# Gate decays of a transformer trunk: four tiles in one stationary operand, off-diagonal tiles from one product and a scalar per row

## The chip, the cores and the metric

The kernel runs on one core of one Trainium2 chip. The metric is the device time of one execution in microseconds, the median over the runs. A core has TensorE (PE in the profile, with its weight loads apart as PEld), VectorE (DVE), ScalarE (ACT), GpSimd (POOL) and SyncE (SP, which here only issues DMAs). The engines run side by side and wait for each other through semaphores.

## The reference, cut to what matters

The program is one layer of a streaming-encoder trunk over 512 tokens of width 1024: a token mixer with two branches (eight heads of attention with forget gates, and four heads of an mLSTM), cross-attention over 256 memory rows, and an MLP of width 4096, all in float32. The change concerns one small piece of the mixer. Both branches add a decay to their logits, which comes from running sums of the log forget gates:

```
c = cumsum(log_sigmoid(fpre))                       # per head, along the tokens
logits = q.k + c[query] - c[key]                    # attention with forget gates
Dlog   = bcum[query] - bcum[key] + ig[key]          # mLSTM; ig is its input gate
```

A softmax over the keys doesn't change if something that depends on the query alone is added to a row. So the kernel needs, for each block of 128 queries and each block of 128 keys up to it, one row of 128 numbers per head: a sum of log forget gates counted from the key, plus the input gate of the key for the mLSTM heads. Twelve such rows (eight heads and four) make one decay tile.

## The kernel before, in words

All the large products are float32 products made of three float32r products (high and low parts), written as 128 x 128 stationary tiles against up to 512 moving columns. They are cut into "halves" of 12 matmuls (line 1486, `half`), which run in one long order that `make_steps` writes out: a list of steps that every engine goes through, each taking its own share of a step. Small pieces of work, the decay among them, are put between the halves at fixed places. The weights come in by DMA (SP, `stage`), ScalarE makes the high part (line 783 through `copy`, in `high_weights`), VectorE the low part (lines 1079 and 1075, `low_weights`), and a ring of twelve slabs holds them for TensorE.

Around the change the order of steps is: four halves of `fox_k` with the take of their results (ScalarE line 783 to `fk_hi`, VectorE line 1159 to `fk_lo`), then the step `("decay", 0)` (line 241: four halves ahead of `conv_q`), then three more halves of `fox_k` with one take, then `("pair_scores", 0)`, the first step that reads `decay`.

The step "decay" has these parts.

- `forget` and `enter`, [128 tokens, 4 blocks, 12 heads] each, hold minus the log forget gates and the input gates. VectorE makes them in the step `gate_turn` (lines 1330 and 1332), long before. POOL sets `enter` to zero at the start (line 722), among the constants that `s_const` counts.
- TensorE, `decays` (line 1549): for each query block i and key block j up to i (ten tiles) it makes a [12, 128] tile in PSUM bank 2 + i. The stationary operand is `enter[:, j, :]` against the identity (line 1556, ten products), then `forget[:, u, :]` for each block u from j on against one of three constant 128 x 128 matrices, `upto`, `beyond` or `minus1` (line 1559, fourteen products). Each of the 24 products has 12 stationary and 128 moving columns, in plain float32. A plain float32 product leaves two records of a weight load and two of a matmul in the trace. Then come running sums for the mLSTM in bank 6: four products `upto` x `forget[:, i, :]` (line 1562) and ten with `upto` or `ones` (line 1565), with 128 stationary and 12 moving columns.
- ScalarE (line 967, recorded as 783): when a bank is done (`s_rows`), one copy to `decay[0:12]` for each query block, four in all, of 128, 256, 384 and 512 columns.
- VectorE (line 1336): four subtractions of the same widths make the low part in `decay[32:44]`, then one copy of 64 partitions x 1280 columns to the other half of the partitions (line 1341), then `c_tile` and `c_all` from bank 6 once `s_sums` is there (lines 1343 and 1345).
- TensorE, `pair_scores` (line 1570): for t = 0 it waits for `s_dlow`, that is for the copy of line 1341, and then reads `decay` as a moving operand (line 1585).

Of the kernel before, what the change touches and what calls it, by code (L numbers as in the profile page):

```python
# [5 lines left out]
F32 = mybir.dt.float32  # L6
# [7 lines left out]
P = 128  # L14
# [33 lines left out]
N_ML = ML_HEADS * NT  # L48
N_X = X_HEADS * NT
X0 = N_ML  # L50
KB = 1024
ALIGN = 512

# [339 lines left out]
def trunk(nc, x, mem, norm_mix, norm_xattn, norm_mem, norm_mlp, w_in, b_fox_f, b_mlstm_i, b_mlstm_f,  # L393
# [6 lines left out]
    with ExitStack() as ctx:  # L400
# [3 lines left out]
        def sb(name, shape, dt=F32):  # L404
            return ctx.enter_context(nc.sbuf_tensor(name, shape, dt))
# [16 lines left out]
        gate16 = sb("gate16", [P, NT, 16])  # L422
        w16_both = sb("w16_both", [P, KT, 48], F32R)
        soft16 = sb("soft16", [P, 3, NT, rows])
        forget = sb("forget", [P, NT, rows])
        enter = sb("enter", [P, NT, rows])
        c_tile = sb("c_tile", [P, NT, rows])
        c_all = sb("c_all", [P, NT, rows])
        stat = sb("stat", [P, 2, 8])
# [50 lines left out]
        beyond = at("beyond", 87, [P, P])  # L480
        minus1 = at("minus1", 87.5, [P, P])
        ones = at("ones", 88, [P, P])

        x_tok = at("x_tok", 24, [P, NT, DM])
        scaled = at("scaled", 72, [P, 2, DM])
# [51 lines left out]

        s_gabs, s_gexp, s_gln, s_forget = sem("s_gabs"), sem("s_gexp"), sem("s_gln"), sem("s_forget")

        s_rows, s_dhigh, s_dlow, s_sums = sem("s_rows"), sem("s_dhigh"), sem("s_dlow"), sem("s_sums")  # L540

        s_qhigh = sem("s_qhigh")
# [65 lines left out]

        def decay_at(i):
            return P * i * (i + 1) // 2  # L610

        n_norm = 3 * NT + 2

# [85 lines left out]
        def _(pool):  # L699
# [20 lines left out]
            fill(pool.memset(decay[:].bitcast(F32), 0.0))  # L720
            fill(pool.memset(conv_u[:], 0.0))
            fill(pool.memset(enter[:], 0.0))
            fill(pool.memset(w16_both[:].bitcast(F32), 0.0))
            pool.wait_ge(s_const, n)
            fill(pool.affine_select(out=ident_b[:], in_=ident_b[:], compare_op=ALU.not_equal, fill=1.0, base=0,
# [55 lines left out]
        def _(act):  # L781
# [142 lines left out]
            for step, n in steps:  # L924
# [38 lines left out]
                    act.wait_ge(s_gexp, 1)  # L963
                    act.activation(soft16[:, 2], soft16[:, 1], ACT.Ln, bias=1.0).then_inc(s_gln, 1)
                elif step == "decay":
                    for i in range(NT):
                        act.wait_ge(s_rows, i + 1)
                        copy(decay[0:rows, decay_at(i):decay_at(i + 1)], bank[2 + i][0:rows, 0:P * (i + 1)])\
                            .then_inc(s_dhigh, 1)
                elif step == "pair_exp":  # L970
                    keys = P * (n % NT + 1)
                    act.wait_ge(s_fpeak, n + 1)
                    if n >= 2:
                        act.wait_ge(s_fturn, n - 1)
                    for d in range(2):
                        act.activation((prob, prob_b)[n % 2][:, d, 0:keys], bank[2 + d][:, 0:keys], ACT.Exp,
                                       bias=peak[:, d:d + 1],
                                       accum_out=pair_total[:, n % 2, d:d + 1]).then_inc(s_fexp, 1)
                elif step == "pair_turned":
                    keys = P * (n % NT + 1)  # L980
                    act.wait_ge(s_fturn, n + 1)
                    if n >= 1:
                        act.wait_ge(s_fvalue, n)
                    copy(prob_t[:, :, 0:keys], two[2][:, :, 0:keys]).then_inc(s_fpt, 1)
                elif step == "probs" and n < X0:
                    _, _, keys = task(n)
                    act.wait_ge(s_peak, n + 1)
                    if n >= 1:
                        act.wait_ge(s_prob, n)
                    act.activation(dwt[:, 0:keys], bank[2 + n % 2][:, 0:keys], ACT.Exp,  # L990
                                   bias=ml_m[:, n % 2, 1:2]).then_inc(s_exp, 1)
                elif step == "probs":
                    act.wait_ge(s_peak, n + 1)
                    if n - X0 >= 2:
                        act.wait_ge(s_pturn, n - 1)
                    act.activation(x_prob[:, n % 2, :], bank[2 + n % 2][:, 0:MEM], ACT.Exp,
                                   bias=peak[:, n % 2:n % 2 + 1], accum_out=total[:, n % 2:n % 2 + 1])\
                        .then_inc(s_exp, 1)
                elif step == "turned" and n < X0:
                    _, _, keys = task(n)  # L1000
                    act.wait_ge(s_pturn, n + 1)
                    if n >= 2:
                        act.wait_ge(s_value, n - 1)
                    else:
                        act.wait_ge(s_fvalue, N_FOX)
                    copy(prob_t[:, n % 2, 0:keys], bank[4][:, 0:keys]).then_inc(s_pt, 1)
                elif step == "turned":
                    h, i = (n - X0) // NT, n % NT
                    act.wait_ge(s_pturn, n + 1)
                    copy(x_prob_t[:, h, :, P * i:P * i + P],  # L1010
                         bank[4 + n % 2][:, 0:MEM].rearrange("p (k t) -> p k t", k=2)).then_inc(s_pt, 1)
                elif step == "fox_split":
                    act.wait_ge(s_fvalue, NT * (n + 1))
                    copy(yf_hi[:, n, :], bank[6 + n % 2][:]).then_inc(s_yfh, 1)
                elif step == "ml_quotient":
                    act.wait_ge(s_prob, NT * (n + 1))
                    if n > 0:
                        act.wait_ge(s_hm, n)
                    act.activation(ml_stat[:, 0, :], ml_top[:, n, :], ACT.Exp, scale=-1.0).then_inc(s_emt, 1)
                elif step == "ml_split":  # L1020
                    act.wait_ge(s_mgate, n + 1)
                    act.activation(ym_hi[:, n, :], ml_h2[:], ACT.Copy, scale=ml_gain[:, n:n + 1]).then_inc(s_ymh, 1)
                elif step == "merge_split":
                    if n == 0:
                        unit_done(act, "gate_ml1")
                    act.wait_ge(s_merged, n + 1)
                    act.activation(act1_hi[:, n, :], gate_f[:, n, :], ACT.Copy, scale=0.5).then_inc(s_merh, 1)
                elif step == "x_split":
                    for d in range(2):
                        act.wait_ge(s_xv, 2 * n + d + 1)  # L1030
                        copy(act2_hi[:, 2 * n + d, :], x_bank(n, d)[:]).then_inc(s_oh, 1)
# [3 lines left out]
        def _(dve):  # L1035
# [243 lines left out]
            for step, n in steps:  # L1279
# [40 lines left out]
                elif step == "gate_turn":  # L1320
# [6 lines left out]

                    dve.wait_ge(s_gln, 1)
                    link(dve.tensor_scalar(soft16[:, 1], f, -1.0, 0.0, ALU.mult, ALU.max))
                    link(dve.tensor_tensor(forget[:], soft16[:, 1], soft16[:, 2], ALU.add))  # L1330
                    dve.wait_ge(s_const, N_CONST)
                    dve.tensor_copy(enter[:, :, FOX_HEADS:rows], gate16[:, :, rows:16]).then_inc(s_forget, 1)
                elif step == "decay":
                    for i in range(NT):
                        dve.wait_ge(s_dhigh, i + 1)
                        dve.tensor_tensor(decay[32:32 + rows, decay_at(i):decay_at(i + 1)],
                                          bank[2 + i][0:rows, 0:P * (i + 1)],
                                          decay[0:rows, decay_at(i):decay_at(i + 1)].bitcast(F32),
                                          ALU.subtract).then_inc(s_dlow, 1)
                    dve.wait_ge(s_dlow, NT)  # L1340
                    dve.tensor_copy(decay[64:P, :], decay[0:64, :].bitcast(F32)).then_inc(s_dlow, 1)
                    dve.wait_ge(s_sums, 1)
                    link(dve.tensor_scalar(c_tile[:], bank[6][:, 0:NT * rows].rearrange("p (i g) -> p i g", i=NT),
# [88 lines left out]
        def _(pe):  # L1432
# [116 lines left out]
            def decays():  # L1549


                pe.wait_ge(s_forget, 1)
                for i in range(NT):
                    for j in range(i + 1):
                        dst = bank[2 + i][0:rows, P * j:P * j + P]
                        pe.matmul(dst, enter[:, j, :], ident[:], start=True, stop=False)
                        for u in range(j, max(i, j + 1)):
                            m = upto if j == i else beyond if u == j else minus1
                            ins = pe.matmul(dst, forget[:, u, :], m[:], start=False, stop=(u == max(i, j + 1) - 1))
                    ins.then_inc(s_rows, 1)  # L1560
                for i in range(NT):
                    pe.matmul(bank[6][:, rows * i:rows * i + rows], upto[:], forget[:, i, :], start=True, stop=True)
                for i in range(NT):
                    for u in range(i + 1):
                        ins = pe.matmul(bank[6][:, 64 + rows * i:64 + rows * i + rows],
                                        (upto if u == i else ones)[:], forget[:, u, :],
                                        start=(u == 0), stop=(u == i))
                ins.then_inc(s_sums, 1)

            def pair_scores(t):  # L1570
# [1 line left out]
                keys, tok = P * (i + 1), slice(P * i, P * i + P)  # L1572
                cols = slice(decay_at(i), decay_at(i) + keys)
                if t == 0:
                    pe.wait_ge(s_dlow, NT + 1)
                if i == 0:
                    taken(pe, GROUP0[UNIT["fox_k"]] + p)
                if t >= 1:
# [161 lines left out]


N_SMALL = 6
N_CONST = 22
N_IDENT = 3


# [23 lines left out]
```

## Time and profile before

| | |
|---|---|
| runs | 948.34, 948.37 and 949.97 us, median 948.37 |
| span of the profiled execution, first to last instruction | 946.1 us, 2.27 below the median; the page gives no other time of this execution |
| TensorE busy | 932.7 us, 99% of the span |
| VectorE, ScalarE busy | 550.7 us (58%), 426.8 us (45%) |
| POOL busy | 15.0 us |
| DMA | 92.10 MB, mean 97 GB/s |

How to read it: the span is what the instructions cover, and the device time of a run lies some two microseconds above it. The busy share of an engine says little alone; what sets the end is told by the chain of work that ended last, followed back from the last instruction.

### The profile page before, as it was taken

The numbers are of one execution on the slowest core, as the hardware profiler recorded it, in microseconds if no ns is written. First come the engines' busy times: TensorE is split into PE (matmuls) and PEld (weight loads), VectorE is DVE, ScalarE is ACT, GpSimd is POOL, SyncE is SP. The second block draws the span as 40 slices with busy tenths as digits, with TensorE's granted clock in tenths as the row PEclk, the third lists the DMA queues.
The fourth block names the chain that finished last, engine by engine and source line by source line (L and its number), as shares of the span: only waits on it lengthen the run. The fifth ranks groups of instructions, "written<-read, shape, count | busy, mean of one in ns | idle before, by whom it ended". The sixth has DMA issues, their size and how long they took to land.

```text
span 946.1 us, 12002 instructions
## 1 busy us (share of the span) xinstructions
PE 932.7 (99%) x4668; PEld 761.4 (80%) x4668; DVE 550.7 (58%) x988; ACT 426.8 (45%) x738; POOL 15.0 (2%) x39
## 2 busy tenths in 40 slices
PE   7999999999999999999999999999999999999997
PEld 5878777777777888889988778998888888888886
DVE  5532776343556763778333534668847876885543
ACT  5541566444433333344434533366446445634523
POOL 4000000000000000000000000000000000000000
PEclk9999999999999999999999999999999999999999
DMA  7311221122111272343521242120541261063202
GB/s 271 127 39 59 89 90 46 45 89 89 45 45 45 89 267 79 118 137 96 194 90 43 94 175 90 45 90 0 175 136 45 89 223 44 1 210 102 89 1 89
DMA packets 44687, 92.10 MB, mean 97 GB/s; under 512 B 1764, under 2 KB 1864, under 8 KB 44632
## 3 DMA queue, kind: packets, MB, share of 16 engines
q1 hardware_dynamic: 43048, 86.02, 27.0%
q0 software_dynamic: 1568, 5.32, 1.6%
q8 instruction: 37, 0.61, 0.3%
q14 instruction: 18, 0.15, 0.0%
q10 hardware_dynamic: 16, 0.00, 0.0%
HBM read 89.24 MB, written 2.10 MB: 97 GB/s over the span
## 4 chain that ended last, share of the span: by engine, by line
PE 94%; DVE 2%; ACT 2%; DMA 1%; issue 0%; SPq 0%; ACTq 0%; DVEq 0%
PE bank L1486 70%; PE bank L1517 12%; PE bank L1642 1%; PE bank L1691 1%; PE bank L1585 1%; PE bank L1612 1%; PE bank L1597 1%; PE bank L1530 1%; PE bank L1629 1%; DMA stage<-in_w_in 1%; PE bank L1669 1%; PE bank L1656 1%; ACT w_hi L783 1%; PE bank L1630 0%; DVE w_lo L1079 0%
## 5 line engine op out<-in xcount | busy, mean ns | idle before, releaser
L1486 PE MATMUL bank<-act_hi,w_hi 128*128 128x512 f32 (+1 forms) x640 | 247.8, 387 | 0.1
L1486 PE MATMUL bank<-act_hi,w_lo 128*128 128x512 f32 (+1 forms) x640 | 242.8, 379 | 0.0
L1486 PE MATMUL bank<-act_lo,w_hi 128*128 128x512 f32 (+1 forms) x640 | 242.4, 379 | 0.0
L1075 DVE TENSOR_TENSOR w_lo<-stage,w_hi 128x1024 fp32r<-128x1024 f32 x130 | 153.2, 1221 | 67.3 <-ACT w_hi L783 67.0
L783 ACT ACTIVATE w_hi<-stage 128x1024 fp32r<-128x1024 f32 x130 | 130.1, 1051 | 90.2 <-PE bank L1486 31.7
L1486 PEld LDWEIGHTS bank<-act_hi,w_lo 128*128 128x128 f32 x640 | 120.4, 188 | 23.2
L1486 PEld LDWEIGHTS bank<-act_hi,w_hi 128*128 128x128 f32 x640 | 120.6, 188 | 21.8 <-DVE w_lo L1075 0.6
L1486 PEld LDWEIGHTS bank<-act_lo,w_hi 128*128 128x128 f32 x640 | 120.6, 188 | 21.5
L1486 PE MATMUL bank<-w_hi,act_hi 128*128 128x512 f32 (+1 forms) x264 | 103.0, 390 | 4.4 <-DVE w_lo L1079 2.2
L1486 PE MATMUL bank<-w_hi,act_lo 128*128 128x512 f32 (+1 forms) x264 | 101.2, 383 | 0.0
L1486 PE MATMUL bank<-w_lo,act_hi 128*128 128x512 f32 (+1 forms) x264 | 101.1, 383 | 0.0
L1079 DVE SCALAR_TENSOR_TENSOR w_lo<-stage,gain_col,w_hi 128x512 fp32r<-128x512 f32 x88 | 60.4, 747 | 27.1 <-ACT w_hi L783 27.1
L1486 PEld LDWEIGHTS bank<-w_hi,act_hi 128*128 128x128 f32 x264 | 49.6, 188 | 15.5 <-issue 3.7
L783 ACT ACTIVATE w_hi<-stage,gain_col 128x512 fp32r<-128x512 f32 x88 | 56.3, 713 | 3.3 <-PE bank L1486 2.5
L1486 PEld LDWEIGHTS bank<-w_hi,act_lo 128*128 128x128 f32 x264 | 49.6, 188 | 9.8
L1486 PEld LDWEIGHTS bank<-w_lo,act_hi 128*128 128x128 f32 x264 | 49.7, 188 | 9.4 <-issue 0.2
L1207 DVE TENSOR_TENSOR act_lo<-ff,act_hi 128x512 fp32r<-128x512 f32 (+1 forms) x32 | 18.9, 592 | 60.1 <-ACT act_hi L783 60.0
L853 ACT ACTIVATE ff<-bank 128x512 f32<-128x512 f32 x32 | 19.0, 594 | 49.0 <-PE bank L1486 49.0
L1517 PE MATMUL bank<-w_hi,act_hi 128*128 128x512 f32 x96 | 37.3, 389 | 0.0
L1517 PE MATMUL bank<-w_lo,act_hi 128*128 128x512 f32 x96 | 37.3, 389 | 0.0
L1517 PE MATMUL bank<-w_hi,ff_lo 128*128 128x512 f32 x96 | 37.3, 389 | 0.0
L783 ACT ACTIVATE act_hi<-bank 128x512 fp32r<-128x512 f32 x32 | 17.6, 596 | 34.9 <-PE bank L1530 29.5
(284 smaller groups left out, 1300.1 us busy)
## 6 DMA issues: line engine op xcount, KB each, us to landing
stage<-in_w_in SPq DMA_DIRECT2D x20, 1024.0 KB, 5.0
stage<-in_w_mlp_in SPq DMA_DIRECT2D x16, 1024.0 KB, 5.2
stage<-in_w_mlp_out SPq DMA_DIRECT2D x16, 1024.0 KB, 5.6
stage<-in_w_xkv SPq DMA_DIRECT2D x8, 1024.0 KB, 5.0
stage<-in_w_mix_out SPq DMA_DIRECT2D x4, 1024.0 KB, 5.0
stage<-in_w_xq SPq DMA_DIRECT2D x4, 1024.0 KB, 5.1
stage<-in_w_xo SPq DMA_DIRECT2D x4, 1024.0 KB, 5.0
x_tok<-in_x SPq DMA_DIRECT2D x4, 512.0 KB, 7.9
```

The costliest lines, as they stand in the source:

```text
L783: return act.activation(dst, src, ACT.Copy, **k)
L853: act.activation(ff[:, t, :], b[:], ACT.Relu).then_inc(free, 1)
L1075: dve.tensor_tensor(w_lo[:, r:r + 2, :], stage_pair(pair), w_hi[:, r:r + 2, :].bitcast(F32), ALU.subtract).then_inc(s_low, 1)
L1079: ins = dve.scalar_tensor_tensor(w_lo[:, r + d, :], stage_pair(pair)[:, d, :], gain_of(pair, d), w_hi[:, r + d, :].bitcast(F32), ALU.mult, ...
L1207: dve.tensor_tensor(act2_lo[:, t, toks], ff[:, t, toks], act2_hi[:, t, toks].bitcast(F32), ALU.subtract).then_inc(s_al, 1)
L1486: ins = pe.matmul(dst, still[q], moving[q], start=(k == 0 and q == 0), stop=(k == nk - 1 and q == 2))
L1517: ins = pe.matmul(dst, s, w[:, slab % RING, :], start=(u == 0 and g == 0), stop=(u == 3 and g == 2))
L1530: ins = pe.transpose(bank[2 + 2 * (n % 2) + b][:, P * q:P * q + P], scaled[:, n % 2, P * k:P * k + P], ident[:])
L1585: pe.matmul(bank[2 + d][:, 0:keys], still, moving, start=(q == 0), stop=False)
L1597: ins = pe.transpose(bank[4 + d][:, P * j:P * j + P], (prob, prob_b)[t % 2][:, d, P * j:P * j + P], ident[:])
L1612: ins = pe.matmul(bank[6 + p % 2][r:r + FOX_HD, P * i:P * i + P], fox_v[:, j, col:col + FOX_HD], prob_t[:, d, P * j:P * j + P], start=(j = ...
L1629: pe.matmul(bank[5][:, 0:keys], ml_q[:, h, P * i:P * i + P], ml_k[:, h, 0:keys], start=True, stop=True)
```

## The change

What it does, by engine:

- `forget` becomes [128, 6, 32] and `enter` [128, 4, 32], cleared by POOL at the start, so that four blocks of 32 columns (12 used) are one stationary operand of 128 columns. Both move to another place in the same memory.
- TensorE: bank 3 gets, for the four key blocks at once (32 partitions each), `enter` against the identity plus `forget` against `beyond`; bank 2 the same with `upto` for the tiles on the diagonal. Two small products in bank 4, with 2 and 1 moving columns, give the sums of one and of two further blocks as one number per row. The running sums in bank 6 become one product with 48 moving columns and four with 48, 36, 24 and 12.
- VectorE first copies the numbers of bank 4 to `late`, and then makes the tiles one and two blocks further from the diagonal by adding that number to the row (two tensor_scalar from PSUM to PSUM, 64 x 128 and 32 x 128).
- ScalarE copies ten tiles of [12, 128] in place of four wider pieces, the six off the diagonal first, and VectorE subtracts ten times. The copy of line 1341 and the work on `c_tile` and `c_all` stay.

```diff
+DECAY_TILES = [(i, j) for i in range(NT) for j in range(i)] + [(i, i) for i in range(NT)]
...
-        forget = sb("forget", [P, NT, rows])
-        enter = sb("enter", [P, NT, rows])
+        late = sb("late", [P, 2])
...
+        forget = at("forget", 88.5, [P, NT + 2, 32])
+        enter = at("enter", 89.5, [P, NT, 32])
...
+        def decay_tile(i, j):
+            return decay[:, decay_at(i) + P * j:decay_at(i) + P * j + P]
+
+        def decay_sums(i, j):
+
+            r, q = (i, 0) if i == j else (j, i - 1 - j)
+            return bank[2 if i == j else 3][32 * r:32 * r + rows, P * q:P * q + P]
...
+            fill(pool.memset(forget[:], 0.0))
...
                 elif step == "decay":
-                    for i in range(NT):
-                        act.wait_ge(s_rows, i + 1)
-                        copy(decay[0:rows, decay_at(i):decay_at(i + 1)], bank[2 + i][0:rows, 0:P * (i + 1)])\
-                            .then_inc(s_dhigh, 1)
+                    for i, j in DECAY_TILES:
+                        if i == j:
+                            act.wait_ge(s_rows, 2)
+                        else:
+                            act.wait_ge(s_late, 2)
+                        copy(decay_tile(i, j)[0:rows, :], decay_sums(i, j)).then_inc(s_dhigh, 1)
...
-                    link(dve.tensor_tensor(forget[:], soft16[:, 1], soft16[:, 2], ALU.add))
                     dve.wait_ge(s_const, N_CONST)
+                    link(dve.tensor_tensor(forget[:, 0:NT, 0:rows], soft16[:, 1], soft16[:, 2], ALU.add))
...
                 elif step == "decay":
-                    for i in range(NT):
-                        dve.wait_ge(s_dhigh, i + 1)
-                        dve.tensor_tensor(decay[32:32 + rows, decay_at(i):decay_at(i + 1)],
-                                          bank[2 + i][0:rows, 0:P * (i + 1)],
-                                          decay[0:rows, decay_at(i):decay_at(i + 1)].bitcast(F32),
-                                          ALU.subtract).then_inc(s_dlow, 1)
-                    dve.wait_ge(s_dlow, NT)
+                    dve.wait_ge(s_rows, 1)
+                    link(dve.tensor_copy(late[:], bank[4][:, 0:2]))
+                    dve.tensor_scalar(bank[3][0:64, P:2 * P], bank[3][0:64, 0:P], late[0:64, 0:1], None, ALU.add)\
+                       .then_inc(s_late, 1)
+                    dve.tensor_scalar(bank[3][0:32, 2 * P:3 * P], bank[3][0:32, 0:P], late[0:32, 1:2], None, ALU.add)\
+                       .then_inc(s_late, 1)
+                    for i, j in DECAY_TILES:
+                        dve.wait_ge(s_dhigh, len(DECAY_TILES) - (NT if i > j else 0))
+                        dve.tensor_tensor(decay_tile(i, j)[32:32 + rows, :], decay_sums(i, j),
+                                          decay_tile(i, j)[0:rows, :].bitcast(F32), ALU.subtract).then_inc(s_dlow, 1)
+                    dve.wait_ge(s_dlow, len(DECAY_TILES))
                     dve.tensor_copy(decay[64:P, :], decay[0:64, :].bitcast(F32)).then_inc(s_dlow, 1)
...
-                for i in range(NT):
-                    for j in range(i + 1):
-                        dst = bank[2 + i][0:rows, P * j:P * j + P]
-                        pe.matmul(dst, enter[:, j, :], ident[:], start=True, stop=False)
-                        for u in range(j, max(i, j + 1)):
-                            m = upto if j == i else beyond if u == j else minus1
-                            ins = pe.matmul(dst, forget[:, u, :], m[:], start=False, stop=(u == max(i, j + 1) - 1))
+                gates_in = enter[:].rearrange("p i r -> p (i r)")
+                from_tile = [forget[:, u:u + NT, :].rearrange("p i r -> p (i r)") for u in range(3)]
+                for b, m in ((3, beyond), (2, upto)):
+                    dst = bank[b][:, 0:P]
+                    pe.matmul(dst, gates_in, ident[:], start=True, stop=False)
+                    ins = pe.matmul(dst, from_tile[0], m[:], start=False, stop=True)
+                    if b == 3:
+                        pe.matmul(bank[4][:, 0:2], from_tile[1], minus1[:, 0:2], start=True, stop=False)
+                        ins = pe.matmul(bank[4][:, 1:2], from_tile[2], minus1[:, 0:1], start=False, stop=True)
                     ins.then_inc(s_rows, 1)
-                for i in range(NT):
-                    pe.matmul(bank[6][:, rows * i:rows * i + rows], upto[:], forget[:, i, :], start=True, stop=True)
-                for i in range(NT):
-                    for u in range(i + 1):
-                        ins = pe.matmul(bank[6][:, 64 + rows * i:64 + rows * i + rows],
-                                        (upto if u == i else ones)[:], forget[:, u, :],
-                                        start=(u == 0), stop=(u == i))
+                pe.matmul(bank[6][:, 0:NT * rows], upto[:], forget[:, 0:NT, 0:rows], start=True, stop=True)
+                for u in range(NT):
+                    ins = pe.matmul(bank[6][:, 64 + rows * u:64 + NT * rows], (ones if u else upto)[:],
+                                    forget[:, 0:NT - u, 0:rows], start=(u == 0), stop=(u == NT - 1))
                 ins.then_inc(s_sums, 1)
```

The last wait of `pair_scores` and the count of constants follow (`s_dlow` 11, `N_CONST` 23).

## Rows read from the trace of the kernel before

**Rows 1.** The page: span, TensorE's busy time, its granted clock in 40 slices

```profile
span 946.1 us, 12002 instructions
...
PE 932.7 (99%) x4668; PEld 761.4 (80%) x4668; DVE 550.7 (58%) x988; ACT 426.8 (45%) x738; POOL 15.0 (2%) x39
...
PEclk9999999999999999999999999999999999999999
```

**Rows 2.** The page: the chain that ended last, share of the span by engine

```profile
PE 94%; DVE 2%; ACT 2%; DMA 1%; issue 0%; SPq 0%; ACTq 0%; DVEq 0%
```

**Rows 3.** Windows: busy us of each engine, then clock, DMA share, GB/s

```profile
76.70:85.30 8.60, 8.60 (x78) 7.64 (x78) 3.43 (x6) 2.25 (x5) 0.00 (x0) 1.00 0.00 0
85.30:93.50 8.20, 8.20 (x37) 6.50 (x38) 1.10 (x3) 1.88 (x2) 0.00 (x0) 1.00 0.00 0
93.50:130.00 36.50, 36.50 (x211) 28.46 (x211) 25.17 (x44) 21.13 (x47) 0.00 (x0) 1.00 0.19 59
```

**Rows 4.** The chain that ended last in order of time: start us, us, what

```profile
76.72 0.32 PE bank L1556 x2
77.04 0.22 PE bank L1559 x2
...
82.06 0.99 PE bank L1562 x8
83.05 2.23 PE bank L1565 x20
85.28 8.28 PE bank L1486 x36
93.57 0.59 PE bank L1585 x8
```

**Rows 5.** Instructions by tile: ns min/median/max, first and last start us, shapes

```profile
L1556 PEld LDWEIGHTS bank<-ident,enter x20: 88/93/93, 76.6 to 81.5; 128*12 128x12 f32 x20
L1556 PE MATMUL bank<-ident,enter x20: 272/273/279, 76.7 to 81.6; 128*12 128x128 f32 x20
...
L1565 PEld LDWEIGHTS bank<-forget,ones x12: 192/192/192, 83.1 to 84.8; 128*128 128x128 f32 x12
```

**Rows 6.** The chain in order of time, mLSTM values, 128 stationary and 128 moving columns

```profile
306.72 0.46 PE bank L1669 x2
...
317.33 0.89 PE bank L1669 x8
```

**Rows 7.** Timeline of ScalarE: start us, us, what, idle before and releaser

```profile
76.76 0.60 ACT L783 ACTIVATE fk_hi<-bank 128x512 fp32r<-128x512 f32 x1 [4.84 <-PE bank L1486]
77.29 0.27 ACT L783 ACTIVATE decay<-bank 12x128 fp32r<-12x128 f32 x1
...
82.10 0.59 ACT L783 ACTIVATE decay<-bank 12x512 fp32r<-12x512 f32 x1 [1.92 <-PE bank L1559]
90.89 0.60 ACT L783 ACTIVATE fk_hi<-bank 128x512 fp32r<-128x512 f32 x1 [8.20 <-PE bank L1486]
```

**Rows 8.** Timeline of VectorE: start us, us, what, idle before and releaser

```profile
63.42 0.17 DVE L1332 COPY enter<-gate 128x16 f32<-128x16 f32 x1
...
77.39 0.69 DVE L1159 TENSOR_TENSOR fk_lo<-bank,fk_hi 128x512 fp32r<-128x512 f32 x1 [4.75 <-ACT fk_hi L783]
78.11 0.28 DVE L1336 TENSOR_TENSOR decay<-bank,decay 12x128 fp32r<-12x128 f32 x1
...
83.43 0.82 DVE L1341 CAST decay<-decay 64x1280 fp32r<-64x1280 f32 x1
85.32 0.21 DVE L1343 TENSOR_SCALAR c_tile<-bank 128x48 f32<-128x48 f32 x1 [1.07 <-PE bank L1565]
...
91.58 0.69 DVE L1159 TENSOR_TENSOR fk_lo<-bank,fk_hi 128x512 fp32r<-128x512 f32 x1 [5.81 <-ACT fk_hi L783]
```

**Rows 9.** Timeline of POOL at the start

```profile
4.45 0.13 POOL L722 MEMSET enter<- 128x48 f32 x1
```

**Rows 10.** Timeline of TensorE at the start: warm-up products, 128 stationary, 128 moving columns

```profile
1.06 2.93 PE L1698 MATMUL bank<-ones 128*128 128x128 f32 x12 [1.06 <-POOL ones L707]
```

More of the change, by code:

```diff
@@ L538, in trunk @@
         s_gabs, s_gexp, s_gln, s_forget = sem("s_gabs"), sem("s_gexp"), sem("s_gln"), sem("s_forget")
+        s_late = sem("s_late")
         s_rows, s_dhigh, s_dlow, s_sums = sem("s_rows"), sem("s_dhigh"), sem("s_dlow"), sem("s_sums")
@@ L1574, in pair_scores @@
                 if t == 0:
-                    pe.wait_ge(s_dlow, NT + 1)
+                    pe.wait_ge(s_dlow, len(DECAY_TILES) + 1)
                 if i == 0:
@@ L1742 @@
 N_SMALL = 6
-N_CONST = 22
+N_CONST = 23
 N_IDENT = 3
```

## The prediction

> **What bounds the kernel now.** I read the page first: TensorE is busy for 932.7 of 946.1 us, and its granted clock stands at the top digit in all 40 slices, that is at 2.4 GHz [rows 1]. The chain that ended last is TensorE for 94% [rows 2]. So time taken from TensorE's own queue counts in full, if nothing else then makes TensorE wait. Whether that holds is read from the place of the change, in three windows: the decay step itself, the three halves behind it, and the stretch where attention begins. TensorE is busy through all three (8.60 of 8.60, 8.20 of 8.20 and 36.50 of 36.50 us), while VectorE has 3.43, 1.10 and 25.17 us of work and ScalarE 2.25, 1.88 and 21.13 us, and in the first two windows the DMA queues move nothing [rows 3]. The reader should see here that only TensorE is short of time, and that the transfers for what comes next have already landed.
>
> The chain in order of time then gives the stretch itself: the first decay product starts at 76.72 us, the next half of `fox_k` at 85.28, so the step costs TensorE 8.56 us; three halves follow without a gap (8.28 us), and `pair_scores` starts at 93.57 [rows 4].
>
> **TensorE's part, before.** From 76.72 to 82.06 there are 24 products with 12 stationary and 128 moving columns: 5.34 us, that is 0.10 for getting started (the first row is 0.32 long, the second 0.22) and 24 x 0.218. Each leaves two records, hence the x2. The four products of line 1562 take 0.99 and the ten of line 1565 take 2.23 us, 0.223 each, though they stream only 12 columns [rows 4]. Why so much for so little is seen in the loads: loading 128 stationary columns takes 192 ns a record, against 93 ns for 12 columns [rows 5]. A product therefore costs about 0.22 us whichever of the two operands is the wide one.
>
> **TensorE's part, after.** Eleven products are left: four with 128 stationary and 128 moving columns, two with 2 and 1 moving columns, five with 12 to 48. What both wide operands cost together isn't in the old decay step, but it is in the mLSTM values: four such products take 0.89 us, 0.2225 each, so load and stream overlap [rows 6]. For the other seven I take the 0.223 of line 1565; fewer moving columns can't go below it, since the load is what counts there, and 48 are still well under 128. Sum: 0.10 + 11 x 0.2225 = 2.55 us. TensorE saves 8.56 - 2.55 = **6.01 us**.
>
> The bounds: the upper end of the price is a product whose load is hidden by nothing, 0.46 us, as the one at 306.72 that starts after a wait [rows 6]; eleven of them are 5.06 us, which leaves a saving of 3.5. That is far, and I don't take it, since the four in a row are the nearer case. The lower end would be that a stationary operand used twice running (`upto`, `ones`) isn't loaded again, three loads or 0.67 us less. Before, `ones` is also used up to three times running and all 12 of its load records are there [rows 5], so I exclude that.
>
> A rule speaks for the upper end. The Trainium skill, TensorE: Matmul & The Clock Gate, Part 3, says that weight loads overlap running matmuls only where they go to another row group; all the stationary operands here fill all rows. By that rule the sum would be the 5.06 us. The trace disagrees, with 0.89 us for four such products in a row.
>
> **The chain on ScalarE and VectorE.** It grows from 9 to 24 instructions, and TensorE's cover for it shrinks, so this is where the gain could be lost. `pair_scores` will want `decay` at 76.72 + 2.55 + 8.28 = 87.55 us. In time of the old trace:
> - Bank 3 and bank 4 are done after four products, at about 77.7. VectorE is then still on `fk_lo` until 78.08 (77.39 + 0.69) [rows 8]; it starts at 78.1.
> - Copy to `late`: 0.17 by the 128 x 16 copy [rows 8]; two tensor_scalar of 128 columns in PSUM, a form that the trace doesn't show: 0.28 each by the subtraction of 12 x 128 at 78.11 [rows 8], and at most 0.69, what 512 columns cost. With 0.1 for waits: 78.9; at most 79.7.
> - ScalarE, idle since the take of `fk_hi`, makes ten copies of 12 x 128. The row gives 0.27 for one [rows 7]: 2.7, until 81.6.
> - VectorE's six first subtractions (0.28 each) run beside the last copies, the four others end at 82.8. The copy of line 1341 adds 0.82: 83.6. `c_tile` and its like, 0.21 each [rows 8], until 84.1; TensorE's sums for them are ready at 79.3.
>
> So `decay` is ready 3.9 us before it is wanted. With nothing overlapped, ten copies then ten subtractions, and the dear tensor_scalar, it is 79.7 + 2.7 + 2.8 + 0.8 = 86.0, still 1.5 us early. I cost the chain at nothing: the three halves hide it. If they didn't, each instruction beyond would cost its 0.27.
>
> Behind it in the queues: the take of `fox_k` on ScalarE (at 90.89 before [rows 7], at 84.9 after) and on VectorE (91.58 [rows 8], 85.6 after). ScalarE is free from 81.6 and VectorE from 84.1, so neither is late, and from there on both engines wait for TensorE again. All that follows hangs on TensorE's progress and moves with it. The weight slabs of the three halves were split before the step, the stages behind them are loaded (no DMA in 17 us [rows 3]), so no transfer has to be faster. No issue of a DMA moves, on SP's or POOL's queue.
>
> **Small edits.** POOL clears 192 and 128 columns instead of 48, which cost 0.13 us at 4.45 [rows 9]; by that price not over 0.8 us more for 320. The arrays are first written at 63 us [rows 8], so this costs nothing. The earlier wait for `s_const` on VectorE was fulfilled long ago, too. The wider rows of `forget` don't alter its 48 written elements per partition.
>
> **Sum.** 946.1 - 6.0 = 940.1 us for the span; the median of the runs stands 2.27 above the span, so 948.37 - 6.01 = **942.4 us**. The slowest of the three runs before is 1.6 us above the median. About 0.2%, or 1.9 us, is what a measurement of this kernel can tell from no change.
>
> **Rivals.**
> - *The loads lie bare.* Each new product costs 0.46 us, as worked out above: saving 3.5, 944.9 us. For it: none of the shown 128-column products is as short as those with 1 and 2 moving columns. Against: the 0.2225 of lines 1669 and 1565.
> - *The decay comes late.* If single tiles on partitions 32, 64 and 96 and PSUM-to-PSUM work cost 0.45 us each instead of 0.27, and nothing overlaps, the chain is 78.1 + 22 x 0.45 + 0.82 + 0.1 = 88.9, TensorE waits 1.4 us and 943.8 us results. Against: the 1.5 us left even without overlap.
> - *The gain is given back.* A later wait that no row here ties to TensorE takes up over 4.1 us of the 6.0: around 947.5 us. Against: the whole stretch 93.5 to 130 has TensorE busy without a gap [rows 3], with the others idle for a third of it.
> - *The clock falls.* After the change seven of eleven products stream almost nothing. If the granted clock drops to 1.2 GHz over the step and the three halves behind it, these 2.55 + 8.28 us double: 942.4 + 10.8 = 953.2 us. It decides from about 6 us of work at the lower level on; there the whole saving is gone. What the lower level costs is seen in the warm-up, 12 records in 2.93 us, 0.24 a record [rows 10] against 0.11 for such records in rows 6. Against: 3.2 us of products with 12 moving columns ran before with a clock of 1.00 [rows 3, 4], and this stretch is now shorter.
> - *It doesn't do what it says.* TensorE might load the same number of operands in another way; the diff has eleven matmul calls against 38, so I give this nothing apart from the chances above.
>
> **How the numbers follow.** The forecast has 0.84 (941.2 to 943.6, which is the sum with the scatter of the runs), bare loads 0.05, late decay 0.03, given back 0.04, the clock 0.04. The range from 941.2 to 945.0 holds the first three. Faster by over 0.2%: 0.84 + 0.05 + 0.03 = 0.92; within 0.2%: 0.04; slower: 0.04.
>
> **What would show it.** In the profile after, the decay step of TensorE should be 2.5 to 2.6 us long, with 22 records, eight of them at 0.11 for the full tiles; `pair_scores` should start at 87.5 to 87.6, with no wait before it; line 1341's copy should end near 83.6 or earlier; and every later start should be 6.0 us earlier, up to a span of 940.1. The prediction is wrong if TensorE idles ahead of `pair_scores`, if the step takes 3.5 us or more, or if the clock of this stretch isn't 1.00.

## The result, and the profile after

The changed kernel takes 940.85 us in the median of five runs (940.62 to 940.90), the kernel before 948.34 (947.04 to 949.97, five runs): a ratio of 0.9919 with a 95% interval of 0.9908 to 0.9931. That is 7.5 us less, where 6.0 were forecast, and it lies 0.35 below 941.2, the lower end of the range. The profiled execution took 940.86 us with a span of 939.1, 7.0 less than the 946.1 of [rows 1].

The page of the changed kernel, beside [rows 1]:

```profile
span 939.1 us, 11910 instructions
...
PE 926.9 (99%) x4614; PEld 757.5 (81%) x4614; DVE 552.2 (59%) x997; ACT 427.8 (46%) x744; POOL 15.6 (2%) x40
```

TensorE has 54 records fewer, which are 27 products of two records each. The chain that ended last in order of time, beside [rows 4] (start us, us, what; line numbers are those of the new kernel: 1575 and 1576 make the tiles, 1578 and 1579 the two small products, 1581 and 1583 the sums, 1504 is a half, 1602 `pair_scores`):

```profile
75.95 0.22 PE bank L1575 x2
76.17 0.22 PE bank L1576 x2
76.39 0.12 PE bank L1578 x2
76.51 0.22 PE bank L1579 x2
76.74 0.33 PE bank L1575 x2
77.06 0.22 PE bank L1576 x2
77.29 0.16 PE bank L1581 x2
77.44 0.86 PE bank L1583 x8
78.31 8.28 PE bank L1504 x36
86.59 0.59 PE bank L1602 x8
```

The step now costs TensorE 78.31 - 75.95 = 2.36 us instead of 8.56, a saving of 6.20. The three halves behind it take the same 8.28 us, and `pair_scores` follows without a wait. The granted clock holds over them (columns as in [rows 3], the clock is the third number from the right):

```profile
78.30:86.60 8.30, 8.30 (x39) 6.60 (x38) 4.68 (x14) 4.21 (x12) 0.00 (x0) 1.00 0.00 0
```

From there on nothing has moved against TensorE: 946.1 - 93.57 = 852.5 us are left before, 939.1 - 86.59 = 852.5 after. The last 0.77 us of the 7.0 lie ahead of the step (76.72 against 75.95).

The chain on the other engines, beside [rows 7] and [rows 8]; first ScalarE's timeline, then VectorE's (start us, us, what, idle before and releaser):

```profile
78.05 2.77 ACT L795 ACTIVATE decay<-bank 12x128 fp32r<-12x128 f32 x10 [1.46 <-DVE bank L1352]
83.91 0.60 ACT L795 ACTIVATE fk_hi<-bank 128x512 fp32r<-128x512 f32 x1 [3.09 <-PE bank L1504]
```

```profile
77.22 0.15 DVE L1349 COPY late<-bank 128x2 f32<-128x2 f32 x1
77.41 0.35 DVE L1350 TENSOR_SCALAR bank<-bank,late 64x128 f32<-64x128 f32 x1
77.68 0.34 DVE L1352 TENSOR_SCALAR bank<-bank,late 32x128 f32<-32x128 f32 x1
79.68 3.00 DVE L1356 TENSOR_TENSOR decay<-bank,decay 12x128 fp32r<-12x128 f32 x10 [1.66 <-ACT decay L795]
82.72 0.82 DVE L1359 CAST decay<-decay 64x1280 fp32r<-64x1280 f32 x1
```

The last copy ends at 83.54, 3.05 us before `pair_scores` at 86.59. So in this pair of profiles TensorE's part is as forecast to within 0.2 us but for the 0.77 at the start, and yet the medians differ by 7.5, 1.5 more than the sum said. The experiments look for the rest.

### The profile page after: what moved, and what is told of

Its sections match the earlier page's. It is cut to its first block, busy times and chain, and to the rows that moved or that the text cites. A ratio compares the mean times of both kernels' runs of the same rounds, so it can differ in the third digit from the quotient of the medians.

```text
span 939.1 us, 11910 instructions
## 1 busy us (share of the span) xinstructions
PE 926.9 (99%) x4614; PEld 757.5 (81%) x4614; DVE 552.2 (59%) x997; ACT 427.8 (46%) x744; POOL 15.6 (2%) x40
## 4 chain that ended last, share of the span: by engine, by line
PE 95%; DVE 2%; ACT 2%; issue 0%; POOL 0%; ACTq 0%; DVEq 0%; POOLq 0%
PE bank L1504 70%; PE bank L1535 12%; PE bank L1659 1%; PE bank L1708 1%; PE bank L1602 1%; PE bank L1629 1%; PE bank L1614 1%; PE bank L1548 1%; PE bank L1646 1%; PE bank L1686 1%; PE bank L1673 1%; ACT w_hi L795 1%; PE bank L1647 0%; PE bank L1720 0%; DVE w_lo L1093 0%
```

## The experiments

Twelve kernels ran in three sessions, each session on another chip and beside the kernel before (23, 27 and 18 runs of it, medians 948.52, 948.55 and 948.53 us). Every run lists its span and TensorE's mean granted clock, and these turned out to be the key.

**e1 and e2: both kernels again.** No edit. The two theories at this point: the start varies by itself, or the change moves it.

> The kernel before, unchanged, to see its start over several executions. Theory A (the start varies by itself): of the 7.0 us by which the span fell, 6.2 are the decay step (8.56 to 2.36) and 0.8 lie ahead of 76 us, where the old execution issued its third weight DMA in 1.18 us instead of 0.46 and everything behind started later. Then the spans of this kernel should spread by some 0.7 us or more around 945.3 to 946.1, and its times reach down to 947.0. Theory B (the change moves the start): the spans stay near 946.1 with a spread of 0.2.

> The changed kernel, unchanged. Theory A: 940.8 again, and the difference to the kernel before in the same session lies between 6.2 us (when that one starts well) and 7.5; 6.2 is the part that belongs to the change. Theory B: 7.0 to 7.5 each time.

Measured: the kernel before has 948.66 us (12 runs), the changed one 940.82 (4 runs), a ratio of 0.9921 (0.9908 to 0.9933) to the 948.52 of the session. Theory A is right that the start varies (e1's step begins at 75.58, e2's at 75.66), but the start doesn't explain the times: e1's profile starts 0.37 us ahead of the changed kernel's and still has a span of 946.6. Its chain that ended last:

```profile
80.92 0.99 PE bank L1562 x8
81.92 2.23 PE bank L1565 x20
84.15 9.89 PE bank L1486 x36
94.04 0.59 PE bank L1585 x8
```

The same 36 products that take 8.28 us in [rows 4] take 9.89 here. Its windows say why (columns as before):

```profile
75.50:84.10 8.60, 8.60 (x78) 7.63 (x78) 3.43 (x6) 2.25 (x5) 0.00 (x0) 1.00 0.00 0
84.10:94.00 9.90, 9.90 (x39) 7.73 (x38) 1.11 (x3) 1.88 (x2) 0.00 (x0) 0.83 0.00 0
...
86.00:88.00 2.00, 2.00 (x6) 1.52 (x6) 0.00 (x0) 0.00 (x0) 0.00 (x0) 0.50 0.00 0
88.00:90.00 2.00, 2.00 (x10) 1.66 (x9) 0.00 (x0) 0.00 (x0) 0.00 (x0) 1.00 0.00 0
```

Less than half a microsecond behind the old decay step the granted clock falls to 0.50, that is from 2.4 to 1.2 GHz, and is back at 1.00 from 88 us on, though TensorE was never idle: busy 8.60 of 8.60 us before the fall. This costs 9.89 - 8.28 = 1.6 us. The profile of e1 against that of the changed kernel thus accounts for the 7.5 us between the spans of 946.6 and 939.1: 6.21 for the step, 1.61 for the halves behind it, less 0.37 for the start, 7.45 in all. In the profile that the prediction was written from it hadn't happened (1.00 in both windows of [rows 3]). Over all 80 runs of the kernel before in these sessions, the spans sort by the clock: 21 with a mean of 0.999 and spans of 945.0 to 945.8 us; 49 with 0.997 or 0.998 and 946.2 to 947.5; 10 with 0.996 and 948.3 to 949.1. The changed kernel has only 938.8 to 939.3 (9 runs). That the upper two levels are one fall and a longer or second one is read from the spans; the profiles that show a fall (e1, e3, e6) are all at 946.6 or 946.7 us, and no profile was taken at 948. (The mean also counts the low clock after the last product, so 0.998 alone proves no fall; the span does.)

**e3: the new place and the POOL memset alone.**

```diff
-        forget = sb("forget", [P, NT, rows])
-        enter = sb("enter", [P, NT, rows])
+        forget = at("forget", 88.5, [P, NT + 2, 32])
+        enter = at("enter", 89.5, [P, NT, 32])
...
+            fill(pool.memset(forget[:], 0.0))
...
-                        pe.matmul(dst, enter[:, j, :], ident[:], start=True, stop=False)
+                        pe.matmul(dst, enter[:, j, 0:rows], ident[:], start=True, stop=False)
```

> The kernel before with only the padded arrays in their new place, the extra POOL memset and the constant count; all products, copies and subtractions as before (12 of the 32 columns of a block are used). Theory A: the same time as before, within its scatter. Theory B: 0.8 to 1.3 us faster, since place and memset would be what moves the start.

Measured: 948.40 us, ratio 0.9999 (0.9991 to 1.0008). Place and memset do nothing. The steps of the later profiles begin between 75.58 and 76.31 us, whichever kernel runs (e7, e8 and e11 have it elsewhere); 76.72 in [rows 4] was one late start, so theory B is out as far as place and memset go. The profile of e3 shows the fall of the clock again (0.83 in the window behind the step, 9.92 us for the three halves).

**e4: new tiles, old sums.**

```diff
-                pe.matmul(bank[6][:, 0:NT * rows], upto[:], forget[:, 0:NT, 0:rows], start=True, stop=True)
-                for u in range(NT):
-                    ins = pe.matmul(bank[6][:, 64 + rows * u:64 + NT * rows], (ones if u else upto)[:],
-                                    forget[:, 0:NT - u, 0:rows], start=(u == 0), stop=(u == NT - 1))
+                for i in range(NT):
+                    pe.matmul(bank[6][:, rows * i:rows * i + rows], upto[:], forget[:, i, 0:rows], start=True, stop=True)
+                for i in range(NT):
+                    for u in range(i + 1):
+                        ins = pe.matmul(bank[6][:, 64 + rows * i:64 + rows * i + rows],
+                                        (upto if u == i else ones)[:], forget[:, u, 0:rows],
+                                        start=(u == 0), stop=(u == i))
```

> The changed kernel with the 14 old products for the running sums (bank 6) put back. From the rows: the sums cost 14 x 0.2225 = 3.12 instead of 5 x 0.215 = 1.08 us, so this should be 2.0 to 2.1 us slower than the changed kernel and 4.1 us faster than the kernel before at an equal start. If products of few moving columns cost by their columns and not by their load, the five new ones would be dearer than I take them and the gap smaller than 1.5.

Measured: spans of 941.1, 941.1 and 941.5 us at a clock of 0.999 and of 942.7, 942.4 and 944.0 at 0.998, 0.997 and 0.996. At full clock it is some 2.1 us above the changed kernel, as expected; but in three of six runs it pays 1 to 3 us on top. The median is 943.69. The profile taken is of a run without a fall, so that these three are falls is read from their spans and clocks.

**e5: old tiles, new sums.** The same edit the other way round, in the kernel before.

> The kernel before with only its 14 products for the running sums replaced by the five of the change; the 24 narrow tile products stay. The step should be 8.56 - 2.04 = 6.5 us long, spans 2.0 us shorter at equal clock. New theory C: the other 1.3 us of the gain come from TensorE's granted clock, which fell to half behind the old step (84.6 to 88 us in the profile of the kernel before on this chip; spans 946.6 at a mean clock of 0.997, 945.6 at 0.999, 948.5 at 0.996), and never behind the new one. If the 24 products with 12 stationary columns bring it about, some executions here still show 0.996 or 0.997, with 1 to 3 us more than the best ones; if the old sums do, all spans lie within 0.5 us, near 943.6.

Measured: spans of 943.2 to 943.5 us in all five runs, median 945.06 us, no fall. Its chain:

```profile
76.11 0.32 PE bank L1556 x2
76.43 0.22 PE bank L1559 x2
...
81.45 0.35 PE bank L1561 x2
81.80 0.86 PE bank L1563 x8
82.67 8.32 PE bank L1486 x36
```

The step is 6.56 us long, 2.0 shorter. In the median this kernel gains 3.5 us on the one before, of which 2.0 are products and 1.5 are the clock. The 24 products with 12 stationary columns alone brought no fall in these five runs; with the old sums behind them 21 of 80 runs had none, so chance is a poor explanation.

**e6: old number of products, wide stationary operands.** The place and the memset of e3 are part of this kernel too, with eight blocks of 32 columns in each array.

```diff
-                        dst = bank[2 + i][0:rows, P * j:P * j + P]
-                        pe.matmul(dst, enter[:, j, :], ident[:], start=True, stop=False)
+                        dst = bank[2 + i][:, P * j:P * j + P]
+                        pe.matmul(dst, enter[:, j:j + NT, :].rearrange("p i r -> p (i r)"), ident[:], start=True, stop=False)
...
-                            ins = pe.matmul(dst, forget[:, u, :], m[:], start=False, stop=(u == max(i, j + 1) - 1))
+                            ins = pe.matmul(dst, forget[:, u:u + NT, :].rearrange("p i r -> p (i r)"), m[:], start=False,
+                                            stop=(u == max(i, j + 1) - 1))
```

> The kernel before with all 24 tile products kept, but with 128 stationary columns in each (the blocks beyond the one used are other blocks or zeros, and land in PSUM partitions that nobody reads). By the rows a product costs 0.2225 instead of 0.218, and the 0.1 us of starting with narrow operands goes: the step is as long as before, 8.5 us. Theory C with width as the cause: the clock doesn't fall (or only as seldom as in the tiles-only kernel) and the median is 946 to 947 instead of 948.5, though not one product less is issued. If width isn't it, but the length of the stretch in plain float32, the spread 0.996 to 0.999 stays and the median is 948.5.

Measured: seven of eleven spans at 944.8 to 945.3 us, three at 946.6 or 946.7 and one at 948.3; median 946.99, ratio 0.9990 (0.9980 to 1.0001). The step takes 8.38 us with more than ten times the stationary columns, so the width is free. Its first product is 0.22 long, not 0.32, and the four products behind the tiles take 0.80 us, not 0.99, which is where the 0.18 us are saved (the 24 tile products take 5.35 against 5.34):

```profile
75.84 0.22 PE bank L1557 x2
76.06 0.22 PE bank L1560 x2
...
81.19 0.80 PE bank L1564 x8
81.99 2.23 PE bank L1567 x20
84.22 9.90 PE bank L1487 x36
```

Falls are rarer than in the kernel before (4 of 11 against 59 of 80), but wide operands don't remove them, and this profile has one (9.90). Whether the width itself makes them rarer isn't shown by eleven runs.

**e9 and e10: needless products that stream little or much.** The changed kernel, with 28 products behind its step that make it as long as the old one.

```diff
                 ins.then_inc(s_sums, 1)
+                for _ in range(28):
+                    pe.matmul(bank[7][:, 0:12], ones[:], upto[:, 0:12], start=True, stop=True)
```

In e10 both 12 are P (128).

> The changed kernel with 28 needless products behind its step (a constant matrix against 12 columns of another, 128 stationary columns, into an unused bank). At 0.2225 each they make the step as long as the old one, 2.4 + 6.2 = 8.6 us. At full clock the span is 945.2. If products that stream few columns are what lets the granted clock fall behind the old step (four spans of eleven were high with 24 wide stationary operands and the old sums, none of five with the sums shortened, half with the new tiles and old sums), it falls here in nearly every execution: clocks of 0.997 or less, spans 946.5 to 949. If it is only the length of the small work, e10 does the same.

> The same 28 products with 128 moving columns instead of 12. The load sets the cost, so the step is again 8.6 us and the span 945.2 at full clock. If few moving columns are the cause, no execution here shows a lower clock: spans within 0.5 us, median time 947.0, between the changed kernel's 940.8 and the old one's 948.5. If length is the cause, it looks like e9. If the moving columns cost time after all, the step is longer than 8.6.

Measured: e9 951.82 us, slower than the kernel before (1.0041, 1.0027 to 1.0055), every one of its six spans at 949.9 to 951.5 with a clock of 0.992 to 0.994. e10 946.97 us, eleven spans at 945.0 to 946.0, none low. The rows of the 28 products and what follows, first e9, then e10:

```profile
78.05 9.62 PE bank L1587 x56
87.67 9.80 PE bank L1504 x36
```

```profile
78.36 6.35 PE bank L1587 x56
84.71 8.21 PE bank L1504 x36
```

In e10 they cost 0.227 each with 128 stationary and 128 moving columns. In e9 the clock falls at 80.5 us, while they run, and stays low into the halves, until 90.7. Up to the fall both kernels run alike, and TensorE is busy throughout in both (8.50 of 8.50 us between 76.0 and 84.5); what differs is 12 or 128 moving columns. The windows of that stretch, e9 and then e10:

```profile
76.00:84.50 8.50, 8.50 (x62) 8.50 (x61) 5.36 (x17) 2.91 (x11) 0.00 (x0) 0.76 0.00 0
```

```profile
76.00:84.50 8.50, 8.50 (x79) 8.50 (x78) 5.36 (x17) 3.17 (x11) 0.00 (x0) 1.00 0.00 0
```

So of theory C this much is shown: a small step of the same length had no fall in eleven runs with 128 moving columns, and one in all six with 12 (one profile each; the other runs by their spans and clocks). The old sums were such products (14 with 12 moving columns); without them the fall is gone (e5).

**e7, e8 and e11: the cover taken away.** Whether the three halves really hide the longer chain is seen when the step stands later.

```diff
-    before(first("conv_q") - 4, ("decay", 0))
+    before(first("conv_q") - 1, ("decay", 0))
```

In e7 this is done to the kernel before, in e8 to the changed one; e11 has the changed one with `- 2`, which leaves one half.

> The kernel before with the decay step moved three halves later, straight ahead of the first pair_scores. In its profile the copy that pair_scores waits for ended at 84.25, 1.0 us ahead of the end of TensorE's step, so the cover was not needed: no wait, times as before (945.6 at full clock). Rival: the copies and the take of fk in the queues come late by some 0.5 us.

> The changed kernel with the same move. Its chain on the two other engines ended 83.54, 5.2 us after TensorE's step (78.31). Without the three halves TensorE should wait those 5.2 us at pair_scores: 944.2 us span instead of 939.0, most of the 6.2 gone. If copies and subtractions overlap better when the engines are otherwise idle, less than 4. If TensorE's idling also makes the granted clock fall, more: 1.7 us for 3.4 us at half clock.

> The changed kernel with the decay step one half earlier than in e8, so that two halves (5.5 us) lie between it and pair_scores... counted in steps: it stands ahead of the last but one half of fox_k, and one half (2.8 us) runs before pair_scores. The chain on the other engines ended 5.2 us after TensorE's step, so TensorE waits some 2.4 to 3.5 us at pair_scores: spans of 941.4 to 942.5 at full clock. If the idle stretch lets the clock fall as in e8 (0.994, spans 945.4 to 946.8), up to 1.7 us more. If the halves cover nothing of the chain (queues on VectorE and ScalarE in the way), as long as e8.

Measured: e7 948.47 us, as the kernel before (1.0004, 0.9994 to 1.0014); it had no need of the cover. e8 947.84 us, 7 us above the changed kernel. e11 944.77 us. TensorE's timeline shows the wait at `pair_scores`, e8 and then e11:

```profile
91.11 0.48 PE L1602 MATMUL bank<-fk_hi,fq_hi 64*128 64x128 f32 x2 [4.84 <-DVE decay L1359]
```

```profile
88.83 0.33 PE L1602 MATMUL bank<-fk_hi,fq_hi 64*128 64x128 f32 x2 [2.45 <-DVE decay L1359]
```

The waits are 4.84 and 2.45 us, against 5.2 and 2.4 to 3.5 expected. The rest is the clock. In e8 it falls at 88.6 us, in the middle of the wait, and the halves behind show the price: 24 products that take 5.54 us at full clock take 6.90. In e11 it is 1.00 through the wait, falls at 90.6, 1.8 us after TensorE has work again, and the same 24 products take 7.15. Small products and idle time both lie ahead of these falls, and the two are not told apart. The rows of e8:

```profile
91.11 1.12 PE bank L1602 x8
92.23 0.33 PE bank L1604 x2
92.56 6.90 PE bank L1504 x24
```

So without cover the changed kernel isn't measurably better than the one before (0.9996, 0.9988 to 1.0005).

**e12: 128 moving columns in the two small products.**

```diff
-                        pe.matmul(bank[4][:, 0:2], from_tile[1], minus1[:, 0:2], start=True, stop=False)
-                        ins = pe.matmul(bank[4][:, 1:2], from_tile[2], minus1[:, 0:1], start=False, stop=True)
+                        pe.matmul(bank[4][:, 0:P], from_tile[1], minus1[:], start=True, stop=False)
+                        ins = pe.matmul(bank[4][:, 1:P], from_tile[2], minus1[:, 0:P - 1], start=False, stop=True)
```

> The changed kernel with its two products of 2 and 1 moving columns streaming 128 and 127 columns instead. Load-bound: the step stays 2.36 to 2.5 us and the time 940.8. If the moving columns added to the load, 0.1 to 0.2 us more in the step.

Measured: 940.58 us, and a step of 2.35 us, from these two rows:

```profile
76.02 0.22 PE bank L1575 x2
...
78.37 8.28 PE bank L1504 x36
```

The moving columns of these products are free, in keeping with the load setting the cost.

## Why the prediction was wrong, point by point

- **What bounds the kernel: right.** TensorE's saved time counts in full; 852.5 us follow `pair_scores` before and after.
- **TensorE's part: right in mechanism, 0.19 us too dear.** The step was put at 0.10 + 11 x 0.2225 = 2.55 us and took 2.36. The 0.10 for getting started doesn't arise with 128 stationary columns: the row of 0.32 in [rows 4] became 0.22 here and in e6. The other 0.09 lie in the five sums, 0.16 + 0.86 = 1.02 for a forecast of 1.11. (The short row of 0.12 gains nothing; the row of 0.33 behind it takes it back, and in e12 both are 0.22.) The prediction also read line 1562 as 0.223 a product; it is 0.99 / 4 = 0.25, because the change from 12 to 128 stationary columns costs 0.19 once (0.99 against the 0.80 of e6).
- **Bare loads: refuted.** No product of the step costs 0.46; e10 has 28 fully wide ones at 0.227. The rule that the prediction named against the change, the Trainium skill, TensorE: Matmul & The Clock Gate, Part 3, doesn't hold for these products; the measurement decides. The prediction gave only half of that part: it also names a background weight buffer as a way to load ahead, and with that the 0.22 us a product agree.
- **The chain on the other engines: right that it is hidden.** The copies took 2.77 us for a forecast of 2.7, the two tensor_scalar 0.35 and 0.34 for 0.28. The ten subtractions took 3.00, could start only behind the sixth copy (79.68) and ended at 82.68, 1.9 us behind the last copy, where 1.2 were forecast. The margin was 3.05 us for a forecast of 3.9. e8 and e11 show what the cover is worth: with none of it TensorE waits for 4.84 us, with one half of it for 2.45.
- **The sum: this step failed.** It carried the saving of one profiled execution over to the median, 948.37 - 6.01, with the remark that the median stands 2.27 above the span. In the 80 runs of the kernel before a run's time stands 1.70 to 1.81 above its own span, and 1.76 in the profiled run of the changed kernel. So the median run before had a span of about 946.6, not 946.1, and it got there another way: the profiled execution started 0.77 us late and kept its clock, the typical one starts on time and loses 1.6 in a fall (e1). The loss by the clock stood in the sum as nothing, and the change takes it away with the step. The miss adds up: 942.36 forecast, less 0.19 for the cheaper step, 0.77 for the start and 2.27 - 1.75 = 0.52, is 940.88, against 940.85 measured. By the 80 runs the old kernel is at 945.0 to 945.8 us of span when its clock holds; taking 6.2 off gives 938.8 to 939.6, which is the changed kernel (938.8 to 939.3).
- **The clock rival: the right mechanism with the wrong sign.** It said that the new products, most of which stream little, could let the clock fall, and held against it that the old step had run at a clock of 1.00 [rows 3]. That was true of one execution in four (21 of 80). The old step was the one that let the clock fall, behind 14 products with 12 moving columns in a row; the kernels with five products in their place and the step in its old position never did (18 runs of the changed kernel, e5 and e12). Its price was too high as well: 10.8 us, where a fall costs 1.6, since the clock is back before the three halves end. And the warm-up of [rows 10], which it took for the lower level, has a granted clock of 1.00 in the profile; that products cost nearly double at 0.50 is seen in e9.
- **The start.** The 0.77 us at the start of the old profile is scatter: e1's step begins at 75.58 with the same kernel, and e3, with the new layout, is no faster.

## What to carry to other kernels

A profile is one execution: where the runs scatter (here 947.0 to 950.0, 3 us for an effect of 7), find out what the levels are before a sum is set against the median, and look at the granted clock behind every stretch of small products, not only behind idle time. On TensorE count products, not columns: in plain float32 a product costs 0.22 us whether 12 or 128 columns are stationary and whether 1 or 128 move, so what lies side by side in one operand is free. That holds at one clock: 28 products of 12 moving columns cost 9.62 us in e9 and 28 of 128 cost 6.35 in e10, since the clock fell in the first. A chain that grows on the other engines costs nothing as long as the work ahead of its reader is longer; measure that margin by moving the step, as in e8 and e11.

## What the runs showed of the hardware that I had not expected

- TensorE's granted clock fell from 2.4 to 1.2 GHz with the engine busy all the time. One profile each shows it for e1, e3, e6 and e9; by the spans it did so in six of six runs with 28 products of 12 moving columns behind the new step, in 59 of 80 with the old step, in 4 of 11 with wide stationary operands in it, and in none of 11 with 28 products of 128 moving columns. Each fall that a profile of the old step shows costs 1.6 us (9.89, 9.92 and 9.90 for 8.28).
- The clock also fell in a wait of 4.84 us (e8, at 88.6 us) and 1.8 us behind one of 2.45 us (e11: 0.81 in the window from 88.8 to 98.0). Small products ran ahead of both waits.
- A narrow stationary operand (12 columns) after wide ones costs 0.10 us once (0.32 against 0.22 for the first product): the trace has its first load begin 0.35 us after the load before it has ended, and with a wide one (e6) there is no such pause. The change back to wide ones costs 0.19 once (0.99 against 0.80 for four products).
- Open: why the old step brings a fall in some executions and not in others, and why the loss comes in two sizes, about 1.5 and 3.2 us of span. Nothing in the code differs between them.
